# Token-major columns of an input projection as one product over two weight slots

## The chip, the cores and the metric

The kernel runs on one core of one Trainium2 chip. The metric is device microseconds of one execution. Times inside a stage are microseconds from the start of the profiled execution's span. TensorE (PE) multiplies, ScalarE (ACT) and VectorE (DVE) do elementwise work, GpSimd (POOL) helps, SyncE (SP) issues most of the transfers.

## The reference

One layer of a hybrid decoder for a prompt of 1024 tokens and 8 x 8 sample tokens, all in float32. The part that matters is the combined input projection:

```python
def project_mix(x, g, w_in):
    h = rmsnorm(x, g) @ w_in
    parts = []
    start = 0
    for size in IN_SPLITS:
        parts.append(h[..., start:start + size])
        start += size
    return parts
```

D_MODEL is 1024. Ahead of it in the layer stands a SwiGLU; behind it a state-space branch (convolution, scan), a sparse-attention branch, an output projection, memory cross-attention and a second SwiGLU. In the same stage the kernel also projects the 256 memory tokens to keys and values (`mem_kv_proj`).

## The kernel before

Each float32 product is made from three passes in a float32r type: operands are split into a high part (rounded by ScalarE) and a low part (the rest, subtracted by VectorE), and TensorE adds high x high, low x high and high x low into PSUM. Of each input row there are KT = 8 tiles of 128, so one output tile takes 8 x 3 = 24 products, each with its own weight load.

The stage `mix_stage` does the projection. All 1092 token columns of the normalised input (`h_hi`, `h_lo`) stay in SBUF. The weights come in 26 pieces, numbered n in the order of `MIX_PIECES`:
- pieces 0 to 7, "xbc": 128 output columns each, transposed output. The weights are the stationary operand, and three groups of 364 tokens move. Each goes into `stage`, then through a convolution of four taps (the first on ScalarE, the others on VectorE) and a SiLU.
- pieces 8 and 9, "nat": the token-major columns, 288 in two halves of `NAT_PIECE` = 144. Here the activations are stationary and the weights move: 9 token tiles (8 of 128 tokens, one of 68), 24 products of 144 columns each (L1848 to L1850). ScalarE copies each result to `nat` (L1943). Step sizes, gates and values of later stages are read from it.
- pieces 10 to 13 "z" and 14 to 21 "proj": as xbc, without the convolution.
- pieces 22 to 25 "mk", "mk", "mv", "mv": the memory tokens, 24 products of 256 columns for each of the two key pieces, 48 for the two value pieces together with two output tiles.

Pieces 0 and 1 are interleaved by token group while the norm still runs; all others go in order. PSUM has R = 4 slots, used in turn: product group d waits until group d-4 has been taken by ScalarE (`taken`).

The weights have two slots in each of three buffers: `raw` (where SyncE's load lands), `w_hi` and `w_lo`; piece n uses slot n % 2. `split` stands twice: on ScalarE (L1865) it waits for the load and for the products of piece n-2 (`done_at`), then copies `raw` to `w_hi`; on VectorE (L1980) it subtracts into `w_lo`. ScalarE calls `split(n + 2)` right after the last eviction of piece n. SyncE issues the load of piece n once piece n-2 has been split (`sp.wait_ge(lo_ready, n - 1)`), and with some of the loads a store of old window rows (L1779) and one of bias rows (L1785). TensorE waits for `lo_ready` of its piece.

Other work in the same in-order programs: ScalarE and VectorE normalise the memory tokens in steps hung to pieces 2, 3, 5, 7 and 8 to 12 (`mem_work`, `mem_normed`), and compute step sizes at pieces 14 to 16. At the start of the stage ScalarE and VectorE make `h_hi` and `h_lo` of the three token groups one after the other; TensorE's small bucket product (L1816) waits for two small loads.

Of a later stage one line is used for comparison: L1333, the compression, whose moving operand is `pages[:, pages_of(part), kv, r, g, :]`, 25 (or 16) pages of 8 neighbouring values each.

Of the kernel before, what the change touches and what calls it, by code (L numbers as in the profile page):

```python
# [1659 lines left out]
def make_bucket_rows():  # L1660
# [15 lines left out]
MI = MEM_HEADS * HEAD_DIM  # L1676


MIX_PIECES = [("xbc", i) for i in range(XBC)] + [("nat", i) for i in range(NAT // NAT_PIECE)] + \
    [("z", i) for i in range(4)] + [("proj", i) for i in range(PROJ)]  # L1680
MIX_PIECES += [("mk", 0), ("mk", 1), ("mv", 0), ("mv", 1)]

# [4 lines left out]
def mix_stage(core, x, gain, sums_in, h_hi, h_lo, i, o, nat, dt, dta, xc, y, rows, store, tail, x_spill, spilled, rows_stored,  # L1687
# [6 lines left out]
    N = len(pieces)  # L1694
    order = [(n, g) for g in range(GROUPS) for n in range(2)]
    for n in range(2, N):
        order += [(n, u) for u in range({"nat": TOK_TILES, "mk": 1, "mv": MT}.get(pieces[n][0], GROUPS))]
    done_at = [max(d for d, u in enumerate(order) if u[0] == n) + 1 for n in range(N)]
    R = 4
    tap_steps = 2 * (TAPS - 1)  # L1700
    with ExitStack() as ctx:
        sb = lambda name, shape, dt=F32: ctx.enter_context(nc.sbuf_tensor(f"mix_{name}", shape, dt))
        raw = sb("w_raw", [P, 2, KT * NAT_PIECE])
        w_hi, w_lo = (sb(f"w_{part}", [P, 2, KT * NAT_PIECE], F32R) for part in ("hi", "lo"))
        stage = sb("stage", [P, 2, PAD + TP])
        old = sb("conv_old", [P, XBC, DEC_BATCH * PAD])
        sample = sb("conv_sample", [P, XBC, DEC_BATCH, PAD + DEC_SEQ])
# [1 line left out]
        rel, hot = sb("rel", [BUCKETS, NSA_HEADS]), sb("hot", [BUCKETS, ROW_LEN])  # L1709
        bias, win = sb("bias_rows", [NSA_HEADS, ROW_LEN]), sb("win_row", [1, ROW_LEN])  # L1710
        ps = ctx.enter_context(nc.psum_tensor("mix_ps", [P, R, 512], F32))
        landed = [core.sem(f"w_landed_{s}") for s in range(2)]
        hi_ready, lo_ready, ps_ready, taken = map(core.sem, ("w_hi_ready", "w_lo_ready", "ps_ready", "ps_taken"))
        stored = [core.sem(f"stored_{s}") for s in range(2)]
        small_landed, padded, old_ready, first_done, tap_done, xc_ready = map(
# [23 lines left out]

        def weight(part, n, k):  # L1740
            w = width(n)
            return part[:, n % 2, k * w:(k + 1) * w]

        def sums(t):
            return xc[:, t, 0:SEQ], xc[:, t, SEQ:TOKENS].rearrange("p (b t) -> p b t", t=DEC_SEQ)
# [3 lines left out]
        with nc.Block() as block:  # L1749

            @block.sync
            def _(sp):
                def load(n):
                    kind, t = pieces[n]
                    if kind in ("mk", "mv"):
                        source = i["w_mem_kv"][:, :, t * P:(t + 1) * P] if kind == "mk" else \
                            i["w_mem_kv"][:, t * KT // 2:(t + 1) * KT // 2, MI:]
                        sp.dma_start(raw[:, n % 2, 0:KT * P].rearrange("p (k c) -> p k c", c=source.shape[2]), source
                                     ).then_inc(landed[n % 2], 16)
                        return  # L1760
                    first = {"xbc": 0, "z": XBC, "proj": XBC + 4, "nat": 0}[kind]
                    source = i["w_nat"] if kind == "nat" else i["w_mix"]
                    sp.dma_start(raw[:, n % 2, 0:KT * width(n)], source[first + t]).then_inc(landed[n % 2], 16)

                load(0)
                load(1)
                for dst, src in ((cw, i["conv_w"]), (cb, i["conv_b"]), (old, i["conv_state"])):
                    sp.dma_start(dst[:], src).then_inc(small_landed, 16)
                for dst, src in ((dtb, i["dt_bias"]), (alog, i["a_log"])):
                    sp.dma_start(dst[:], src).then_inc(step_landed, 16)  # L1770
                sp.dma_start(rel[:], i["rel_bias"]).then_inc(rel_landed, 16)
                sp.dma_start(hot[:], i["bucket_rows"]).then_inc(rel_landed, 16)
                sp.dma_start(mem, i["mem"]).then_inc(mem_landed, 16)
                sp.dma_start(x_spill, x[:]).then_inc(spilled, 16)
                for n in range(2, N):
                    sp.wait_ge(lo_ready, n - 1)
                    load(n)
                    if 4 <= n < 4 + DEC_BATCH:
                        sp.dma_start(o["win_old"][n - 4:n - 3], i["win_rows"][n - 4:n - 3]).then_inc(win_copied, 16)  # L1779
                    h = n - 6  # L1780
                    if h == 0:
                        sp.wait_ge(filled, 4)
                    if 0 <= h <= NSA_HEADS:
                        row = bias[h:h + 1, :] if h < NSA_HEADS else win[:]
                        sp.dma_start(rows[h:h + 1], row.rearrange("h (o u) -> h o u", o=1).to_broadcast([1, P, ROW_LEN])  # L1785
                                     ).then_inc(rows_stored, 16)
                late_loads(sp)
                for n in range(2 * MT):
                    sp.wait_ge(mem_kept, n + 1)
                    sp.dma_start((o["mem_kt"] if n < MT else o["mem_v"])[:, n % MT, :], mem_rows[n]  # L1790
                                 ).then_inc(mem_stored, 16)
                sp.wait_ge(mem_stored, 16 * 2 * MT)
                sp.wait_ge(spilled, 16)
                sp.wait_ge(rows_stored, 16 * (NSA_HEADS + 1))
# [19 lines left out]
            def _(pe):  # L1814
# [3 lines left out]
                for d, (n, u) in enumerate(order):  # L1818
# [7 lines left out]
                    if kind == "mv":  # L1826
                        pe.wait_ge(norm.rms_ready, GROUPS)
                        tokens = slice(u * P, (u + 1) * P)
                        for k in range(t * KT // 2, (t + 1) * KT // 2):
                            c = slice(k % (KT // 2) * MI, (k % (KT // 2) + 1) * MI)  # L1830
                            mm = passes(pe, sums_in[:, u, 0:MI], mem_hi[:, k, tokens], mem_lo[:, k, tokens],
                                        w_hi[:, n % 2, c], w_lo[:, n % 2, c], k == 0, k == KT - 1)
                        mm.then_inc(ps_ready, 1)
                        continue
                    if d >= R:
                        pe.wait_ge(taken, d - R + 1)
                    for k in range(KT):
                        hi, lo = weight(w_hi, n, k), weight(w_lo, n, k)
                        if kind == "mk":
                            pe.wait_ge(mem_lo_ready, k + 1)  # L1840
                            mm = passes(pe, ps[:, d % R, 0:MEM_TOKENS], hi, lo, mem_hi[:, k, :], mem_lo[:, k, :],
                                        k == 0, k == KT - 1)
                            continue
                        if kind == "nat":
                            rows_of, w = tok_rows(u), NAT_PIECE
                            t = slice(u * P, u * P + rows_of)
                            at = ps[:rows_of, d % R, 0:w]
                            pe.matmul(at, h_hi[:, k, t], hi, start=k == 0, stop=False)  # L1848
                            pe.matmul(at, h_lo[:, k, t], hi, start=False, stop=False)
                            mm = pe.matmul(at, h_hi[:, k, t], lo, start=False, stop=k == KT - 1)  # L1850
                            continue
# [7 lines left out]
            def _(act):  # L1859
                def split(n):  # L1860
                    w = KT * width(n)
                    act.wait_ge(landed[n % 2], n // 2 * 16 + 16)
                    if n >= 2:
                        act.wait_ge(ps_ready, done_at[n - 2])
                    act.activation(w_hi[:, n % 2, 0:w], raw[:, n % 2, 0:w], ACT.Copy).then_inc(hi_ready, 1)  # L1865

                def first_tap(t):
                    if t == 0:
# [42 lines left out]
                def mem_work(n):  # L1911
# [5 lines left out]
                    if n in range(8, 12):  # L1917
                        for k in range(2 * (n - 8), 2 * (n - 7)):
                            mem_round(k)

                norm.scalar(act, [lambda: split(0), lambda: split(1)])
                for d, (n, u) in enumerate(order):
                    kind, t = pieces[n]
# [16 lines left out]
                    if kind == "nat":  # L1940
                        if u == TOK_TILES - 1:
                            act.wait_ge(nat_cleared, 1)
                        act.activation(nat[:tok_rows(u), u, t * NAT_PIECE:(t + 1) * NAT_PIECE],  # L1943
                                       ps[:tok_rows(u), d % R, 0:NAT_PIECE], ACT.Copy).then_inc(taken, 1)
                    elif kind == "z":
                        act.activation(y[:, t, groups(u)], at, ACT.Silu).then_inc(taken, 1)
                    else:
                        if kind == "xbc" and u == GROUPS - 1:
                            c = SEQ - u * TG
                            act.activation(sample[:, t, :, PAD:], at[:, c:c + SAMPLE].rearrange(  # L1950
                                "p (b t) -> p b t", t=DEC_SEQ), ACT.Copy)
                        act.activation(stage[:, n % 2, PAD + u * TG:PAD + (u + 1) * TG], at, ACT.Copy
                                       ).then_inc(taken, 1)
                    if d + 1 < done_at[n]:
                        continue
                    if kind in ("xbc", "proj"):
# [2 lines left out]
                            act.dma_start(tail[t], stage[:, n % 2, SEQ:SEQ + TAIL]).then_inc(stored[n % 2], 16)  # L1959
                        else:  # L1960
                            act.dma_start(store[t], stage[:, n % 2, PAD:]).then_inc(stored[n % 2], 16)
                    if n + 2 < N:
                        split(n + 2)
                    mem_work(n)
                    step_work(n)
                    if kind == "xbc":
                        first_tap(t)
                        if t:
                            silu(t - 1)
                    if n == XBC:  # L1970
                        silu(XBC - 1)
                for s in range(2):
                    act.wait_ge(stored[s], 16 * (XBC + PROJ) // 2)
# [2 lines left out]
            def _(dve):  # L1976
                def split(n):
                    w = KT * width(n)
                    dve.wait_ge(hi_ready, n + 1)
                    dve.tensor_tensor(w_lo[:, n % 2, 0:w], raw[:, n % 2, 0:w], w_hi[:, n % 2, 0:w].bitcast(F32),  # L1980
                                      ALU.subtract).then_inc(lo_ready, 1)

                def taps(t):
                    a, s = sums(t)
# [1872 lines left out]
```

## Time and profile before

| | |
|---|---|
| median of 3 runs | 2855.14 us (2852.42 to 2857.01) |
| span of the profiled execution | 2849.8 us; of this execution only the span is known |
| TensorE busy | 2632.0 us, 92% of the span |
| VectorE, ScalarE busy | 1587.1 and 1004.0 us |
| mean granted clock of TensorE | 0.948 |
| this stage | about 797 to 1124 us of the span |

The span goes from the first to the last instruction; the runs are timed from outside, so they are some us longer. "PE busy" counts a product from its start to its modelled end, and products overlap: what one of many costs is read from the distance between starts. A granted clock of 1.00 is full speed.

### The profile page before, as it was taken

To read this page: it belongs to the slowest core of one execution; us is meant where nothing else is said; L and a number is where in the kernel's file an instruction comes from. 1 tells how busy PE (TensorE), PEld (TensorE's weight loads), DVE (VectorE), ACT (ScalarE), POOL (GpSimd) and SP (SyncE) were. 2 spreads that over 40 slices of the span, in tenths; PEclk is the share of its full clock that TensorE was granted. 3 is DMA by queue.
4 is the path that set the end of the run, shared out by engine and by line. 5 is a ranking of instruction groups with operands and counts; after the bars stand their busy time and mean duration, and the time that the engine had idled before them with its cause. 6 is when DMAs were issued, how large, how long until landed. Compare 5 with 4: busy or idle time off the path is not lost. (4 is left out here: it accounts for less than half of the span.)

```text
span 2849.8 us, 46940 instructions
## 1 busy us (share of the span) xinstructions
PE 2632.0 (92%) x18766; PEld 2480.5 (87%) x18766; DVE 1587.1 (56%) x2908; ACT 1004.0 (35%) x2116; POOL 172.1 (6%) x226
## 2 busy tenths in 40 slices
PE   6999999999979998999699997797779999999998
PEld 6999999999979998798566774697669999999997
DVE  7766666544264111343467763665586666665434
ACT  6333333411144222221256662344453333332112
POOL 0000000000100000110200003130200000000002
PEclk9999999999989999899589998898989999999999
DMA  3222222522035324130310005303012222233221
GB/s 102 76 80 73 81 75 73 195 77 77 1 137 111 42 76 148 58 99 12 97 30 23 9 1 194 122 12 106 16 42 82 75 76 84 69 118 127 77 77 63
DMA packets 121994, 220.26 MB, mean 77 GB/s; under 512 B 12835, under 2 KB 76755, under 8 KB 120243
## 3 DMA queue, kind: packets, MB, share of 16 engines
q1 hardware_dynamic: 115922, 201.51, 22.3%
q10 hardware_dynamic: 2880, 9.07, 0.8%
q0 software_dynamic: 2976, 6.68, 0.7%
q8 instruction: 150, 2.46, 0.4%
q14 instruction: 66, 0.53, 0.1%
HBM read 170.80 MB, written 48.24 MB: 77 GB/s over the span
## 5 line engine op out<-in xcount | busy, mean ns | idle before, releaser
L684 PE MATMUL ffn_gate_up<-ffn_h_hi,ffn_w 128*128 128x272 f32 x1912 | 558.7, 292 | 47.3 <-DVE ffn_w L842 33.6
L685 PE MATMUL ffn_gate_up<-ffn_h_lo,ffn_w 128*128 128x272 f32 x1912 | 556.8, 291 | 0.0
L686 PE MATMUL ffn_gate_up<-ffn_h_hi,ffn_w 128*128 128x272 f32 x1912 | 556.1, 291 | 0.0
L684 PEld LDWEIGHTS ffn_gate_up<-ffn_h_hi,ffn_w 128*128 128x128 f32 x1912 | 363.9, 190 | 51.2 <-DVE ffn_h_lo L837 20.4
L686 PEld LDWEIGHTS ffn_gate_up<-ffn_h_hi,ffn_w 128*128 128x128 f32 x1912 | 363.9, 190 | 0.0
L685 PEld LDWEIGHTS ffn_gate_up<-ffn_h_lo,ffn_w 128*128 128x128 f32 x1912 | 363.7, 190 | 0.0
L1044 DVE SCALAR_TENSOR_TENSOR x<-ffn_down,x 128x364 f32<-128x364 f32 (+1 forms) x240 | 126.6, 535 | 309.9 <-PE ffn_down L256 309.9
L842 DVE TENSOR_TENSOR ffn_w<-ffn_w_raw,ffn_w 128x512 fp32r<-128x512 f32 x264 | 181.1, 687 | 97.0 <-ACT ffn_w L550 96.8
L550 ACT ACTIVATE ffn_w<-ffn_w_raw 128x512 fp32r<-128x512 f32 x264 | 159.9, 624 | 91.8 <-PE ffn_down L686 75.6
L254 PE MATMUL mix_ps<-h_mix_hi,mix_w_hi 128*128 128x364 f32 x480 | 162.7, 339 | 7.9 <-issue 5.1
L684 PE MATMUL ffn_down<-ffn_h_hi,ffn_w 128*128 128x272 f32 x552 | 162.5, 294 | 7.5 <-DVE ffn_w L842 5.9
L685 PE MATMUL ffn_down<-ffn_h_lo,ffn_w 128*128 128x272 f32 x552 | 161.0, 292 | 0.0
L255 PE MATMUL mix_ps<-h_mix_lo,mix_w_hi 128*128 128x364 f32 x480 | 160.9, 335 | 0.0
L686 PE MATMUL ffn_down<-ffn_h_hi,ffn_w 128*128 128x272 f32 x552 | 160.7, 291 | 0.0
L256 PE MATMUL mix_ps<-h_mix_hi,mix_w_lo 128*128 128x364 f32 x480 | 160.6, 335 | 0.0
L1980 DVE TENSOR_TENSOR mix_w_lo<-mix_w_raw,mix_w_hi 128x1024 fp32r<-128x1024 f32 (+1 forms) x26 | 32.1, 1233 | 196.9 <-ACT mix_w_hi L1865 196.9
L1333 PE MATMUL ssd_hid_ps<-ssd_pages,ssd_cmp_w 128*128 128x128 f32 (+1 forms) x1024 | 141.3, 297 | 0.0
L1333 PEld LDWEIGHTS ssd_hid_ps<-ssd_pages,ssd_cmp_w 128*128 128x128 f32 x1024 | 134.2, 195 | 2.4
L2472 DVE TENSOR_REDUCE pn_neg_max<-pn_s_ps 128x1 f32<-128x640 f32 (+7 forms) x128 | 90.4, 707 | 78.5 <-PE pn_s_ps L2297 42.5
L661 ACT ACTIVATE ffn_h_hi<-ffn_h_raw 128x1088 fp32r<-128x1088 f32 x44 | 48.7, 1107 | 232.9 <-DMA ffn_h_raw<-scratch_ffn_act 232.9
L594 ACT ACTIVATE ffn_sums<-ffn_sums 128x544 f32<-128x544 f32 x88 | 58.0, 659 | 203.6 <-DVE ffn_sums L897 203.6
L254 PE MATMUL ffn_down<-ffn_h_hi 128*128 128x364 f32 (+1 forms) x384 | 126.2, 329 | 0.0
(532 smaller groups left out, 6370.3 us busy)
## 6 DMA issues: line engine op xcount, KB each, us to landing
ffn_w_raw<-in_w_ffn_in SPq DMA_DIRECT2D x88, 512.0 KB, 3.9
scratch_ffn_act<-ffn_prod SPq DMA_DIRECT2D x88, 272.0 KB, 2.6
ffn_h_raw<-scratch_ffn_act SPq DMA_DIRECT2D x44, 544.0 KB, 7.4
mix_w_raw<-in_w_mix SPq DMA_DIRECT2D x20, 512.0 KB, 3.4
ffn_h_raw<-in_w_ffn_out SPq DMA_DIRECT2D x16, 512.0 KB, 9.1
ssd_pages<-in_cmp_pages SPq DMA_DIRECT2D x64, 128.0 KB, 2.1
ffn_w_sum<-in_w_ffn_out SPq DMA_DIRECT2D x14, 512.0 KB, 11.3
scratch_x<-x SPq DMA_DIRECT2D x1, 4368.0 KB, 17.7
```

The source lines that it names most:

```text
L254: pe.matmul(out, w_hi, x_hi, start=start, stop=False)
L255: pe.matmul(out, w_hi, x_lo, start=False, stop=False)
L256: return pe.matmul(out, w_lo, x_hi, start=False, stop=stop)
L550: act.activation(w[:, a, 0, :], fresh(a), ACT.Copy).then_inc(w_hi_ready, 1)
L594: act.activation(gate_view(u), gate_view(u), ACT.Silu).then_inc(gate_done, 1)
L684: pe.matmul(out, hi, x_hi, start=start, stop=False, skip_group_check=chained)
L685: pe.matmul(out, hi, x_lo, start=False, stop=False, skip_group_check=chained)
L686: mm = pe.matmul(out, lo, x_hi, start=False, stop=stop, skip_group_check=chained)
L842: dve.tensor_tensor(w[:, a, 1, :], fresh(a), w[:, a, 0, :].bitcast(F32), ALU.subtract).then_inc(w_ready, 1)
L1044: dve.scalar_tensor_tensor(xT[:, t, cols], dn_bank(d), 0.5, xT[:, t, cols], ALU.mult, ALU.add).then_inc(dn_added, 1)
L1333: mm = pe.matmul(hp[j % 2][:, 1 - later:1 - later + w].rearrange("p (b n) -> p b n", n=PAGES), w1s[:, kv, k, hh * P:(hh + 1) * P], pages[: ...
L2472: m = dve.tensor_reduce(neg_max[:, u % 2, 0:1], s[:, 0:w], AX_X, ALU.max, negate=True)
```

## The change

The two nat halves become one product of 288 moving columns. Their weights lie in two slots that are not neighbours, so the moving operand is two runs of 144 columns (slots 0 and 2 of three). For this the halves are loaded in the order second, first, so that piece 8 has slot 2 and piece 9 slot 0. Both must be split before the first product; the splits of pieces 9 and 10 move to fixed places in ScalarE's order (after group 0 of piece 7 and after token tile 2). The eviction takes 288 columns at once.

The buffers change too. There are three slots in place of two, and `raw` and `w_lo` are now the same memory, under two types (`in_two_types`): the low part is subtracted in place. So a load may start only when the products of the piece that had the slot, n-3, are done. ScalarE's `split` no longer waits for products. Three loads, not two, are issued at the start.

```diff
+NAT_FIRST, NAT_LAST, W_SLOTS = XBC, XBC + 1, 3
+MIX_PIECES = [("xbc", i) for i in range(XBC)] + [("nat", 1), ("nat", 0)] + \
...
     for n in range(2, N):
-        order += [(n, u) for u in range({"nat": TOK_TILES, "mk": 1, "mv": MT}.get(pieces[n][0], GROUPS))]
-    done_at = [max(d for d, u in enumerate(order) if u[0] == n) + 1 for n in range(N)]
+        if n != NAT_FIRST:
+            order += [(n, u) for u in range({"nat": TOK_TILES, "mk": 1, "mv": MT}.get(pieces[n][0], GROUPS))]
+    done_at = [max(d for d, u in enumerate(order) if u[0] == max(n, NAT_LAST if n == NAT_FIRST else 0)) + 1
+               for n in range(N)]
...
-        raw = sb("w_raw", [P, 2, KT * NAT_PIECE])
-        w_hi, w_lo = (sb(f"w_{part}", [P, 2, KT * NAT_PIECE], F32R) for part in ("hi", "lo"))
+        w_hi = sb("w_hi", [P, W_SLOTS, KT * NAT_PIECE], F32R)
+        raw, w_lo = in_two_types(nc, ctx, "mix_w_lo", [P, W_SLOTS, KT * NAT_PIECE])
...
+        def nat_weight(part, k):
+
+            low, high = NAT_LAST % W_SLOTS, NAT_FIRST % W_SLOTS
+            return part[:, low:high + 1:high - low, k * NAT_PIECE:(k + 1) * NAT_PIECE]
...
-                load(0)
-                load(1)
+                for n in range(W_SLOTS):
+                    load(n)
...
-                for n in range(2, N):
-                    sp.wait_ge(lo_ready, n - 1)
+                for n in range(W_SLOTS, N):
+                    sp.wait_ge(ps_ready, done_at[n - W_SLOTS])
                     load(n)
...
                         if kind == "nat":
-                            rows_of, w = tok_rows(u), NAT_PIECE
+                            rows_of = tok_rows(u)
                             t = slice(u * P, u * P + rows_of)
-                            at = ps[:rows_of, d % R, 0:w]
+                            at = ps[:rows_of, d % R, 0:NAT].rearrange("p (s c) -> p s c", s=2)
...
                 def split(n):
                     w = KT * width(n)
-                    act.wait_ge(landed[n % 2], n // 2 * 16 + 16)
-                    if n >= 2:
-                        act.wait_ge(ps_ready, done_at[n - 2])
-                    act.activation(w_hi[:, n % 2, 0:w], raw[:, n % 2, 0:w], ACT.Copy).then_inc(hi_ready, 1)
+                    act.wait_ge(landed[n % W_SLOTS], n // W_SLOTS * 16 + 16)
+                    act.activation(w_hi[:, n % W_SLOTS, 0:w], raw[:, n % W_SLOTS, 0:w], ACT.Copy).then_inc(hi_ready, 1)
...
+                early_splits = {(NAT_FIRST - 1, 0): NAT_LAST, (NAT_LAST, 2): NAT_LAST + 1}
...
-                        act.activation(nat[:tok_rows(u), u, t * NAT_PIECE:(t + 1) * NAT_PIECE],
-                                       ps[:tok_rows(u), d % R, 0:NAT_PIECE], ACT.Copy).then_inc(taken, 1)
+                        act.activation(nat[:tok_rows(u), u, :], ps[:tok_rows(u), d % R, 0:NAT], ACT.Copy
+                                       ).then_inc(taken, 1)
...
+                    if (n, u) in early_splits:
+                        split(early_splits[n, u])
...
-                    if n + 2 < N:
-                        split(n + 2)
-                    mem_work(n)
-                    step_work(n)
+                    for m in ((NAT_FIRST, NAT_LAST) if kind == "nat" else (n,)):
+                        if m + 2 < N and m + 2 not in early_splits.values():
+                            split(m + 2)
+                        mem_work(m)
+                        step_work(m)
```

## Rows read from the trace of the kernel before

**Rows 1.** The page's first part: busy time, share of the span, instructions.

```profile
span 2849.8 us, 46940 instructions
PE 2632.0 (92%) x18766; PEld 2480.5 (87%) x18766; DVE 1587.1 (56%) x2908; ACT 1004.0 (35%) x2116; POOL 172.1 (6%) x226
```

**Rows 2.** TensorE by stretches: from:to, length, busy, products started, granted clock, transfers.

```profile
core 0: us, PE busy (x), PEclk, DMA share, GB/s
100.00:150.00 50.00, 50.00 (x399) 1.00 0.25 81
918.30:964.50 46.20, 46.20 (x434) 1.00 0.32 45
1050.00:1108.00 58.00, 58.00 (x351) 1.00 0.27 93
1108.00:1125.00 17.00, 12.54 (x101) 0.99 0.28 96
```

**Rows 3.** Timeline of TensorE, token-major stretch: start, duration, line, operands.

```profile
918.44 0.23 PE L1848 MATMUL mix_ps<-mix_w_hi,h_mix_hi 128*128 128x144 f32 x1
...
939.83 0.23 PE L1848 MATMUL mix_ps<-mix_w_hi,h_mix_hi 128*68 128x144 f32 x1
...
941.46 0.27 PE L1848 MATMUL mix_ps<-mix_w_hi,h_mix_hi 128*128 128x144 f32 x1
...
964.51 0.38 PE L254 MATMUL mix_ps<-h_mix_hi,mix_w_hi 128*128 128x364 f32 x1
```

**Rows 4.** Timeline of TensorE: first memory projection (24 products), compression (32 each).

```profile
1108.32 0.28 PE L254 MATMUL mix_ps<-mixed_r,mix_w_hi 128*128 128x256 f32 x1
...
1111.03 0.28 PE L256 MATMUL mix_ps<-mixed_r,mix_w_lo 128*128 128x256 f32 x1
...
1155.86 5.68 PE L1333 MATMUL ssd_hid_ps<-ssd_pages,ssd_cmp_w 128*128 128x200 f32 x32
...
1218.12 3.84 PE L1333 MATMUL ssd_hid_ps<-ssd_pages,ssd_cmp_w 128*128 128x128 f32 x32
```

**Rows 5.** Transfers issued in 790 to 1125: size of one, us to landing.

```profile
mix_w_raw<-in_w_mix SPq DMA_DIRECT2D x20, 512.0 KB, 3.4
...
scratch_bias_rows<-mix_bias_rows SPq DMA_DIRECT2D x8, 200.0 KB, 9.2
mix_w_raw<-in_w_nat SPq DMA_DIRECT2D x2, 576.0 KB, 3.8
```

**Rows 6.** Timeline around the last xbc pieces: idle before and its releaser in brackets.

```profile
906.66 0.23 ACT L1950 ACTIVATE mix_conv_sample<-mix_ps 128x64 f32<-128x64 f32 x1 [3.46 <-PE mix_ps L256]
...
911.26 0.46 ACT L1952 ACTIVATE mix_stage<-mix_ps 128x364 f32<-128x364 f32 x1
...
914.62 0.28 DVE L1991 SCALAR_TENSOR_TENSOR x<-mix_conv_sample,mix_conv_w,x 128x64 f32<-128x64 f32 x1
...
920.89 1.36 DVE L1980 TENSOR_TENSOR mix_w_lo<-mix_w_raw,mix_w_hi 128x1152 fp32r<-128x1152 f32 x1 [6.00 <-ACT mix_w_hi L1865]
```

**Rows 7.** Timeline of the memory projections: last load, its rounding, first products of values.

```profile
1111.81 0.39 SPq L1758 DMA_DIRECT2D mix_w_raw<-in_w_mem_kv  x1
...
1114.76 0.28 PE L254 MATMUL ffn_gate_up<-mix_w_hi,mixed_r 128*128 128x256 f32 x1
...
1115.87 1.06 ACT L1865 ACTIVATE mix_w_hi<-mix_w_raw 128x1024 fp32r<-128x1024 f32 x1 [0.52 <-DMA mix_w_raw<-in_w_mem_kv]
...
1118.24 0.38 PE L254 MATMUL ffn_gate_up<-mix_w_hi,mixed_r 128*128 128x256 f32 x1 [0.49 <-DVE mix_w_lo L1980]
```

**Rows 8.** Timeline of the stage's start.

```profile
797.10 0.81 SPq L1763 DMA_DIRECT2D mix_w_raw<-in_w_mix  x2
...
800.77 1.06 ACT L1865 ACTIVATE mix_w_hi<-mix_w_raw 128x1024 fp32r<-128x1024 f32 x1 [1.80 <-DMA mix_w_raw<-in_w_mix]
...
803.44 1.50 PE L1816 MATMUL ffn_gate_up<-mix_hot,mix_rel 32*8 32x400 f32 x2 [7.56 <-DMA mix_hot<-in_bucket_rows]
...
835.27 0.64 PE L254 MATMUL mix_ps<-h_mix_hi,mix_w_hi 128*128 128x364 f32 x1 [5.11 <-issue]
```

More of the change, by code:

```diff
@@ L1676 @@
 MI = MEM_HEADS * HEAD_DIM
-MIX_PIECES = [("xbc", i) for i in range(XBC)] + [("nat", i) for i in range(NAT // NAT_PIECE)] + \
+NAT_FIRST, NAT_LAST, W_SLOTS = XBC, XBC + 1, 3
+MIX_PIECES = [("xbc", i) for i in range(XBC)] + [("nat", 1), ("nat", 0)] + \
     [("z", i) for i in range(4)] + [("proj", i) for i in range(PROJ)]
@@ L1711, in mix_stage @@
         ps = ctx.enter_context(nc.psum_tensor("mix_ps", [P, R, 512], F32))
-        landed = [core.sem(f"w_landed_{s}") for s in range(2)]
+        landed = [core.sem(f"w_landed_{s}") for s in range(W_SLOTS)]
         hi_ready, lo_ready, ps_ready, taken = map(core.sem, ("w_hi_ready", "w_lo_ready", "ps_ready", "ps_taken"))
@@ L1741, in weight @@
             w = width(n)
-            return part[:, n % 2, k * w:(k + 1) * w]
+            return part[:, n % W_SLOTS, k * w:(k + 1) * w]
+        def nat_weight(part, k):
+            low, high = NAT_LAST % W_SLOTS, NAT_FIRST % W_SLOTS
+            return part[:, low:high + 1:high - low, k * NAT_PIECE:(k + 1) * NAT_PIECE]
         def sums(t):
@@ L1757, in load @@
                             i["w_mem_kv"][:, t * KT // 2:(t + 1) * KT // 2, MI:]
-                        sp.dma_start(raw[:, n % 2, 0:KT * P].rearrange("p (k c) -> p k c", c=source.shape[2]), source
-                                     ).then_inc(landed[n % 2], 16)
+                        sp.dma_start(raw[:, n % W_SLOTS, 0:KT * P].rearrange("p (k c) -> p k c", c=source.shape[2]),
+                                     source).then_inc(landed[n % W_SLOTS], 16)
                         return
@@ L1762, in load @@
                     source = i["w_nat"] if kind == "nat" else i["w_mix"]
-                    sp.dma_start(raw[:, n % 2, 0:KT * width(n)], source[first + t]).then_inc(landed[n % 2], 16)
-                load(0)
-                load(1)
+                    sp.dma_start(raw[:, n % W_SLOTS, 0:KT * width(n)], source[first + t]
+                                 ).then_inc(landed[n % W_SLOTS], 16)
+                for n in range(W_SLOTS):
+                    load(n)
                 for dst, src in ((cw, i["conv_w"]), (cb, i["conv_b"]), (old, i["conv_state"])):
@@ L1831, in _ @@
                             mm = passes(pe, sums_in[:, u, 0:MI], mem_hi[:, k, tokens], mem_lo[:, k, tokens],
-                                        w_hi[:, n % 2, c], w_lo[:, n % 2, c], k == 0, k == KT - 1)
+                                        w_hi[:, n % W_SLOTS, c], w_lo[:, n % W_SLOTS, c], k == 0, k == KT - 1)
                         mm.then_inc(ps_ready, 1)
@@ L1837, in _ @@
                     for k in range(KT):
-                        hi, lo = weight(w_hi, n, k), weight(w_lo, n, k)
+                        if kind == "nat":
+                            hi, lo = nat_weight(w_hi, k), nat_weight(w_lo, k)
+                        else:
+                            hi, lo = weight(w_hi, n, k), weight(w_lo, n, k)
                         if kind == "mk":
@@ L1969, in _ @@
                             silu(t - 1)
-                    if n == XBC:
+                    if kind == "nat":
                         silu(XBC - 1)
@@ L1979, in split @@
                     dve.wait_ge(hi_ready, n + 1)
-                    dve.tensor_tensor(w_lo[:, n % 2, 0:w], raw[:, n % 2, 0:w], w_hi[:, n % 2, 0:w].bitcast(F32),
-                                      ALU.subtract).then_inc(lo_ready, 1)
+                    dve.tensor_tensor(w_lo[:, n % W_SLOTS, 0:w], raw[:, n % W_SLOTS, 0:w],
+                                      w_hi[:, n % W_SLOTS, 0:w].bitcast(F32), ALU.subtract).then_inc(lo_ready, 1)
                 def taps(t):
```

## The prediction

> **What bounds the kernel now.** I read the page's totals first: TensorE is busy 2632.0 of 2849.8 us [rows 1], so a stage is shortened mainly by giving TensorE less to do in it. Next the busy time by stretches, with the granted clock [rows 2]. The token-major products fill 918.3 to 964.5 with TensorE busy in all 46.20 us, and the later column pieces fill 1050 to 1108 in the same way; the granted clock is 1.00 in both, the 2.4 GHz level. Nobody else holds the stage up in these stretches: ScalarE sits idle 3.46 us for a product before it can take it [rows 6]. So time removed from TensorE between about 845 and 1108 comes off the end, unless a wait grows in its place. Only at the two ends of the stage does TensorE wait: at the start for ScalarE, which rounds the normalised input and frees no PSUM slot until then (TensorE goes on at 835.27 after 5.11 us idle [rows 8]), and in the memory projections after 1108, where it is busy 12.54 of 17 us [rows 2].
>
> Third, the timeline of TensorE in the token-major stretch, by starts [rows 3]. From 918.44 to 939.83 stand 8 token tiles of 24 products: 21.39/192 = 0.1114 us each. The ninth tile has 68 tokens, and its 24 products of the same 144 columns take 1.63/24 = 0.0679 us. The moving operand is the same in both, the stationary one is 128 or 68 columns wide: so a full tile is paced by loading its weights (the activations), not by its 144 moving columns. Both pieces together go from 918.44 to 964.51, 46.07 us for 432 products.
>
> **The change, part by part.**
>
> *Products.* 432 become 216, each with one weight load and 288 moving columns. No row has 288 columns, so I interpolate: 272 columns cost 50/399 = 0.1253 us and 364 cost 58/351 = 0.1652 us, both with full 128-column loads [rows 2]. The slope is 0.0399/92 = 0.000434 us per column, which gives 0.1253 + 16 x 0.000434 = 0.1322 us at 288. From below, 256 columns take 2.71/23 = 0.1178 us [rows 4], and the slope from the 68-token tile (0.0679 at 144) is 0.000446: 0.1321, the same. This is above the 0.1114 of a load, so the load goes under cover and streaming sets the pace, in the 68-token tile too. 216 x 0.1322 = 28.6 us in place of 46.07: **17.5 us less**. The lower end is the price of 272 columns, 216 x 0.1253 = 27.1 us, 19.0 less.
>
> Row and rule part here on the size. The rows give 0.1253 us at 272 columns. The Trainium skill (TensorE: Matmul & The Clock Gate, Back-to-back issue gap) has a warm gap of N/2.4 + 2.5 ns, which is 115.8 ns at 272 and 122.5 at 288; as an estimate from that page the stretch would take 26.5 us and 19.6 would be saved. The row at 272 is 8% above the rule, so the sum goes by the rows.
>
> *Two runs.* The moving operand is now two runs of 144 columns in weight slots 0 and 2. The trace has no such operand. The nearest is the compression product, whose 200 columns lie in 25 runs of 8: (5.68 - 0.28)/31 = 0.174 us, the last one's own 0.28 taken off [rows 4], where the line above gives 0.094 for 200 columns in one run. Charged by breaks that is 0.080/24 = 3.3 ns a break, so 216 x 3.3 ns = 0.7 us here; the other end is nothing. A run of 144 is nearer to one piece than to runs of 8: I take 0 and keep 0.7 for the range (the reading by columns is a rival below).
>
> *Three slots.* ScalarE's rounding no longer waits for the products of two pieces before, since a third slot is there; but it stands at the same place of ScalarE's order, after the eviction of the piece two before, and so is not earlier. The load of piece n used to follow the split of piece n-2; now SyncE waits for the last product of piece n-3, because the low part lies where the raw weights landed. For the long pieces that is later by most of a piece, 3 x 24 x 0.1652 = 11.9 us, but the rounding that needs it comes one whole piece after the issue, and a load lands in 3.4 to 3.8 us [rows 5]: nothing. Stores that go with load n (old window rows, bias rows) move later with it; what reads them is in later stages.
>
> *Into the token-major piece.* It needs both splits before its first product, where before it needed one. Piece 6 ends at about 906.6 [rows 6]; the load of the second half is issued then and lands by 910.4. ScalarE rounds it after the first eviction of piece 7 (911.7) in about 1.06 x 1152/1024 = 1.2 us. VectorE is in the convolution until 914.9, then subtracts for 1.36 us [rows 6]: ready at 916.3, 2.1 us ahead of 918.44. Cost 0; behind it only the next convolution taps move by 1.36 us. If the load took 9.2 us, as bias-row stores do [rows 5], the ready time would be about 919.5, a stall of 1 us.
>
> *Out of it.* It ends at 918.44 + 28.6 = 947.0. The next piece's split has been done inside it (after its third tile). SyncE holds the loads of the two pieces after that until 947.0: landed 950.4, split by 952.8 (2.37 us from rounding to product, [rows 7]), needed at 947.0 + 11.9 = 958.9. ScalarE stands in that wait for some 3 us with evictions queued behind it; four PSUM slots carry TensorE to 947.0 + 4 x 3.96 = 962.8. VectorE stands in the memory norm from about 932 until ScalarE rounds its first tile at 947; nothing else is due. Cost 0, with 6 us of cover.
>
> *The memory projections.* These pieces are short, so "three pieces before" is close. In times of before: the third one's load is now issued when piece 21 ends, some 0.2 after the first projection product starts at 1108.32 [rows 4], and lands, as the fourth's does now (1111.81 to 1115.87 [rows 7]), in 4.06 us: 1112.6, ready 2.37 later at 1115.0, where it starts at 1114.76 now. Late by 0.2. The fourth is issued at the end of the first projection, 1111.03 + 0.28 = 1111.3, 0.5 earlier than now: ready 1117.7, and its predecessor ends at 1115.0 + 2.8 = 1117.8; it starts at 1118.24 now. **0.4 less**; the bounds are 0.5 less and, if the two loads in flight slow each other by as much as one landing, 3.6 more.
>
> *Start.* A third load goes ahead of the small ones. Load 0 gates the norm chain; with one load behind it, it landed in 3.67 us (797.10 to 800.77 [rows 8]) against a median of 3.4 [rows 5], so another behind costs at most 0.3: I take **0.3 more**. The small bucket product, now at 803.44, moves too, but TensorE is paced by the norm until 835.
>
> Evictions become 9 in place of 18, on an engine that waits: 0. The subtraction writes over its own input: same instruction, 0.
>
> **Sum** against the profiled execution: 2849.8 - 17.5 - 0.4 + 0.3 = 2832.2 us of span. The median of the runs is 5.3 above that span, and only the span of the profiled execution is known, so I move the median: 2855.14 - 17.6 = **2837.5 us**.
>
> **Rivals.**
> *The two runs stream slowly* (slower than before). If the 0.174 us of the scattered operand is a rate and not a price per break, it is 0.87 ns a column, 288 x 0.87 = 0.25 us, and 216 x 0.25 = 54 us: 8 us longer, 2863. It decides where a product costs over 46.07/216 = 0.213 us. For it: the row exists. Against: its 128-column form, in runs of 8 too, takes (3.84 - 0.28)/31 = 0.115 us, hardly over a load. Chance 0.05.
> *Load and stream do not overlap* (the change halves nothing that is free). Then 0.1114 + 0.1322 = 0.2436 us a product, 52.6 us, 2861.5. The Trainium skill (same page, The mechanism) has weight loads overlapping products in flight only where the row groups differ, which full-height loads never do. Against it: at 272 columns 0.1253 us are measured, only 0.014 more than a load alone. Chance 0.03.
> *Late loads give some back*: at the projections (up to 3.6 us), into the token-major piece (1 us). 2838.5 to 2843. For it: two loads now fly together. Chance 0.10.
>
> **How the numbers follow.** The forecast has 0.80; 0.02 is for what I don't see. The range takes the price of 272 columns, the 0.7 of the breaks, the late loads and the spread of the runs shown (2.7 below, 1.9 above the median): 2834 to 2843. A difference of 0.2%, 5.7 us, is about what can be told from no change. Faster 0.91: forecast, late loads and half the unseen. Slower 0.07: the first two rivals, below the 0.08 they hold since an effect half their size would still be near no change. Same 0.02.
>
> **What would show it.** Right: 216 products of 288 columns 0.132 us apart, about 28.6 us from first to last, no TensorE idle at either border, the granted clock still 1.00, the fourth projection starting when the third ends. Wrong: a spacing near 0.25 us; a wait of TensorE for a split at the first token-major product or at the second piece behind it; a stage end that comes back by several us after 1108.

## The result and the profile after

The changed kernel takes 2837.14 us (median of 4 runs, 2835.47 to 2837.77), the kernel before 2856.07 us in the same series (4 runs): the ratio is 0.9941, with an interval of 0.9927 to 0.9954, so 13 to 21 us less. The forecast was 2837.5 us.

The profiled execution took 2835.47 us; its span and totals, to be held against [rows 1]:

```profile
span 2833.8 us, 46465 instructions
PE 2610.4 (92%) x18550; PEld 2455.0 (87%) x18550; DVE 1586.6 (56%) x2908; ACT 1003.1 (35%) x2107; POOL 171.7 (6%) x226
```

The 216 products and 9 evictions are gone, TensorE is busy 21.6 us less, and nobody else has more to do. TensorE by stretches (from:to, length, busy with products started, granted clock, transfers), as in [rows 2]:

```profile
core 0: us, PE busy (x), PEclk, DMA share, GB/s
100.00:150.00 50.00, 50.00 (x399) 1.00 0.25 81
916.90:945.60 28.70, 28.70 (x218) 1.00 0.25 46
1031.00:1089.00 58.00, 58.00 (x350) 1.00 0.29 94
1089.00:1105.80 16.80, 12.58 (x100) 0.98 0.40 127
```

Other stages' products and those of the later pieces run as before. The token-major stretch has TensorE busy from end to end at a granted clock of 1.00, the 2.4 GHz level, and is shorter. Its timeline (start, duration, line, operands), as in [rows 3]:

```profile
916.98 0.30 PE L1860 MATMUL mix_ps<-mix_w_hi,h_mix_hi 128*128 128x288 f32 x1
...
942.47 0.29 PE L1860 MATMUL mix_ps<-mix_w_hi,h_mix_hi 128*68 128x288 f32 x1
945.63 0.33 PE L254 MATMUL mix_ps<-h_mix_hi,mix_w_hi 128*128 128x364 f32 x1
```

From 916.98 to 945.63 are 28.65 us, where there were 46.07: 17.42 us less. Eight full tiles take 25.49/192 = 0.1328 us a product, the tile of 68 tokens 3.16/24 = 0.1317. With 144 columns these were 0.1114 and 0.0679 [rows 3]; now the full and the short tile cost nearly the same, which is how one sees that the columns set the pace and no longer the weight load.

**The borders.** The first five rows of this timeline lie before the token-major piece and answer to [rows 6], the others lie behind it (in brackets: idle before, and its releaser):

```profile
905.19 0.34 SPq L1771 DMA_DIRECT2D mix_w_lo<-in_w_nat  x1
906.20 1.17 ACT L1875 ACTIVATE mix_w_hi<-mix_w_lo 128x1152 fp32r<-128x1152 f32 x1 [0.42 <-ACT mix_stage L1963]
907.40 1.36 DVE L1994 TENSOR_TENSOR mix_w_lo_r<-mix_w_lo,mix_w_hi 128x1152 fp32r<-128x1152 f32 x1 [4.32 <-ACT mix_w_hi L1875]
910.10 1.16 ACT L1875 ACTIVATE mix_w_hi<-mix_w_lo 128x1152 fp32r<-128x1152 f32 x1
913.30 1.35 DVE L1994 TENSOR_TENSOR mix_w_lo_r<-mix_w_lo,mix_w_hi 128x1152 fp32r<-128x1152 f32 x1
...
945.82 0.33 SPq L1771 DMA_DIRECT2D mix_w_lo<-in_w_mix  x1
948.96 1.06 ACT L1875 ACTIVATE mix_w_hi<-mix_w_lo 128x1024 fp32r<-128x1024 f32 x1 [2.11 <-DMA mix_w_lo<-in_w_mix]
950.05 1.23 DVE L1994 TENSOR_TENSOR mix_w_lo_r<-mix_w_lo,mix_w_hi 128x1024 fp32r<-128x1024 f32 x1 [3.06 <-ACT mix_w_hi L1875]
```

Into the piece, the second split is done at 913.30 + 1.35 = 914.65, 2.3 us ahead of the first product. Out of it, the load held back to the end is issued at 945.82, ScalarE stands 2.11 us for it, and the split is done at 951.28, while the piece that needs it starts at 945.63 + 11.9 = 957.5: 6.2 us to spare. TensorE's rows show no idle time from 900 to 960.

**The end of the stage**, the memory projections, answering to [rows 4, 7]:

```profile
1089.39 0.28 PE L254 MATMUL mix_ps<-mixed_r,mix_w_hi 128*128 128x256 f32 x1
...
1089.58 3.21 SPq L1766 DMA_DIRECT2D mix_w_lo<-in_w_mem_kv  x2
...
1093.86 1.06 ACT L1875 ACTIVATE mix_w_hi<-mix_w_lo 128x1024 fp32r<-128x1024 f32 x1 [1.06 <-DMA mix_w_lo<-in_w_mem_kv]
...
1096.23 0.39 PE L254 MATMUL ffn_gate_up<-mix_w_hi,mixed_r 128*128 128x256 f32 x1 [0.29 <-DVE mix_w_lo_r L1994]
...
1097.02 1.06 ACT L1875 ACTIVATE mix_w_hi<-mix_w_lo 128x1024 fp32r<-128x1024 f32 x1 [0.65 <-DMA mix_w_lo<-in_w_mem_kv]
...
1102.12 0.28 PE L256 MATMUL ffn_gate_up<-mix_w_hi,mixed_r 128*128 128x256 f32 x1
```

ScalarE now waits for both last loads (1.06 and 0.65 us). The third projection starts 6.84 us after the first, 6.44 before; the fourth 10.00 after it, 9.92 before [rows 4, 7]. The fourth does not start when the third's products end, as the prediction expected: VectorE finishes its split only at 1099.34, and it starts at 1099.39, some 0.2 us late.

**The start**, answering to [rows 8]:

```profile
796.22 1.28 SPq L1771 DMA_DIRECT2D mix_w_lo<-in_w_mix  x3
...
800.20 1.06 ACT L1875 ACTIVATE mix_w_hi<-mix_w_lo 128x1024 fp32r<-128x1024 f32 x1 [2.11 <-DMA mix_w_lo<-in_w_mix]
...
805.55 1.50 PE L1825 MATMUL ffn_gate_up<-mix_hot,mix_rel 32*8 32x400 f32 x2 [10.55 <-DMA mix_hot<-in_bucket_rows]
```

The first rounding begins 3.98 us after the loads' issue, 3.67 before: 0.31 later.

**The stage against the rest.** The stage can be measured by itself, from ScalarE's table load at its start to the first product of the next stage (L1361). These are timeline starts of six profiled executions; three are the changed kernel, and the other two kernels come below.

| execution | from | to | stage | span | span less stage |
|---|---|---|---|---|---|
| before | 797.11 | 1124.67 | 327.6 | 2849.8 | 2522.2 |
| slots alone (e1) | 797.33 | 1125.1 | 327.8 | 2853.5 | 2525.7 |
| changed | 796.23 | 1105.83 | 309.6 | 2833.8 | 2524.2 |
| changed (e2) | 796.02 | 1105.4 | 309.4 | 2834.2 | 2524.8 |
| changed (e8) | 795.89 | 1105.7 | 309.8 | 2837.2 | 2527.4 |
| early evictions (e7) | 797.26 | 1101.3 | 304.0 | 2827.6 | 2523.6 |

The stage is 18.0 us shorter, the same to 0.4 us in three executions. What lies outside it differs by 5 us among executions without any difference in code there; that the first pair's spans differ by 16.0 rather than 18.0 is of this kind, and no cause for it was looked for.

### The profile page after: what moved, and what is told of

The parts are those of the page before. It is cut to its first block and busy times, and to the rows that moved or that the text cites. A ratio compares the mean times of both kernels' runs of the same rounds, so it can differ in the third digit from the quotient of the medians.

```text
span 2833.8 us, 46465 instructions
## 1 busy us (share of the span) xinstructions
PE 2610.4 (92%) x18550; PEld 2455.0 (87%) x18550; DVE 1586.6 (56%) x2908; ACT 1003.1 (35%) x2107; POOL 171.7 (6%) x226
## 5 line engine op out<-in xcount | busy, mean ns | idle before, releaser
L256 PE MATMUL mix_ps<-h_mix_hi,mix_w_lo_r 128*128 128x364 f32 x480 | 159.3, 332 | 0.0
L256 PE MATMUL ffn_down<-ffn_h_hi,ffn_h_lo 128*128 128x364 f32 (+1 forms) x384 | 126.1, 328 | 0.0
```

The source lines that it names most:

```text
L256: return pe.matmul(out, w_lo, x_hi, start=False, stop=stop)
```

## The experiments

**The slots without the wide product.** Is the gain that of the products, or of the third slot and the moved splits? Everything of the change stays, but the two halves are multiplied one after the other:

```diff
-                            pe.matmul(at, h_hi[:, k, t], hi, start=k == 0, stop=False)
-                            pe.matmul(at, h_lo[:, k, t], hi, start=False, stop=False)
-                            mm = pe.matmul(at, h_hi[:, k, t], lo, start=False, stop=k == KT - 1)
+                            if k:
+                                continue
+                            for half in range(2):
+                                for j in range(KT):
+                                    hi, lo = (nat_weight(w, j)[:, half, :] for w in (w_hi, w_lo))
+                                    out = at[:, half, :]
+                                    pe.matmul(out, h_hi[:, j, t], hi, start=j == 0, stop=False)
+                                    pe.matmul(out, h_lo[:, j, t], hi, start=False, stop=False)
+                                    mm = pe.matmul(out, h_hi[:, j, t], lo, start=False, stop=j == KT - 1)
```

> The changed kernel with its three slots, but each product of 288 columns made as two of 144, so 432 products and 432 weight loads again. If halving the weight loads is the whole gain, the token-major stretch goes back from 28.65 us to about 46.1 (8 tiles x 48 x 0.1114 us and 48 x 0.0679), and the kernel to the time before: ratio to before between 0.998 and 1.002. If the slots or the order of loads brought part of the gain, the time stays below before by that part.

Measured: 2853.35 us, ratio 1.000 (0.999 to 1.001). The timeline of TensorE:

```profile
918.72 0.23 PE L1866 MATMUL mix_ps<-mix_w_hi,h_mix_hi 128*128 128x144 f32 x1
...
964.80 0.38 PE L254 MATMUL mix_ps<-h_mix_hi,mix_w_hi 128*128 128x364 f32 x1
```

46.08 us, to 0.01 the stretch of before. The slots, the loads and the moved splits are worth nothing within the interval; the gain comes from making one product of two, so that one load serves 288 columns. That it is the load and not the mere number of products shows in the tile of 68 tokens, whose shorter load did not set the pace: there two times 1.63 us before [rows 3] became 3.16.

**The changed kernel beside it**, unedited, on the same chip:

> The changed kernel again, on the same chip as the halves, for a comparison on the same runs: ratio to before 0.994, 17 to 18 us less; the token-major stretch 28.6 us.

Measured: 2835.73 us, ratio 0.9935 (0.9918 to 0.9952), stretch 28.65 us again (916.52 to 945.17).

**Breaks in the moving operand.** The prediction had a price of 3.3 ns a break from the compression row [rows 4]. Here the moving operand is read in 36 runs of 8, then in 18 of 16, with the same columns in another order (the eviction puts them back):

```diff
-            return part[:, low:high + 1:high - low, k * NAT_PIECE:(k + 1) * NAT_PIECE]
+            return part[:, low:high + 1:high - low, k * NAT_PIECE:(k + 1) * NAT_PIECE].rearrange(
+                "p s (a c) -> p a s c", c=8)
...
```

> The changed kernel with the 288 moving columns read in 36 runs of 8, alternately from the two slots; the eviction puts them back in order. Price per break (3.3 ns): 0.132 + 34 x 0.0033 = 0.245 us a product, stretch 53 us. Half rate for runs of 8: 0.25 us a product, 54 us. These two agree here; if runs cost nothing, 28.6 us stay.

> The same with 18 runs of 16. Price per break: 0.132 + 16 x 0.0033 = 0.185 us a product, stretch 40 us. If only runs under 16 values are slow, so that a run of 16 streams at full rate: 0.132 us, 28.6 us.

Measured, one run each: 2836.77 and 2832.28 us. The stretch from its first product to the next piece, with runs of 8:

```profile
917.52 0.30 PE L1861 MATMUL mix_ps<-mix_w_hi,h_mix_hi 128*128 128x288 f32 x1
...
947.32 0.33 PE L254 MATMUL mix_ps<-h_mix_hi,mix_w_hi 128*128 128x364 f32 x1
```

and with runs of 16:

```profile
917.21 0.29 PE L1861 MATMUL mix_ps<-mix_w_hi,h_mix_hi 128*128 128x288 f32 x1
...
946.44 0.33 PE L254 MATMUL mix_ps<-h_mix_hi,mix_w_hi 128*128 128x364 f32 x1
```

29.80 and 29.23 us. Against 28.65 with one break per product, 34 more breaks cost 1.15/216 = 5.3 ns a product and 16 more cost 2.7 ns: 0.16 and 0.17 ns a break. It is a price per break, and twenty times smaller than the one read from the compression. So that row was dear for another reason.

**Plain float32.** The compression differs in one more thing: its operands are float32, those here float32r. The operands of the token-major products are read as plain float32, with the same values:

```diff
-                            hi, lo = nat_weight(w_hi, k), nat_weight(w_lo, k)
+                            hi, lo = (nat_weight(w, k).bitcast(F32) for w in (w_hi, w_lo))
...
+                            a_hi, a_lo = (a[:, k, t].bitcast(F32) for a in (h_hi, h_lo))
...
```

> The changed kernel with the token-major operands, moving and stationary, read as plain float32 in place of the float32r type. If the 0.174 us of the compression product comes from its plain type, which its operands have, a product of 288 columns costs 0.24 to 0.25 us and the stretch 52 to 54 us. If it comes from its page strides or its output, 28.6 us stay.

Measured, one run: 2912.32 us. TensorE at the first products, and where the next piece starts:

```profile
916.80 0.65 PE L1861 MATMUL mix_ps<-mix_w_hi,h_mix_hi 128*128 128x288 f32 x2
917.28 0.65 PE L1862 MATMUL mix_ps<-mix_w_hi,h_mix_lo 128*128 128x288 f32 x2
...
1021.34 0.55 PE L254 MATMUL mix_ps<-h_mix_hi,mix_w_hi 128*128 128x364 f32 x1
```

The "x2" is the point: each product written in the code is two instructions of TensorE, 104.54/216 = 0.484 us for both, 0.242 each, 0.84 ns a column. The type was the cause, but the amount expected was off by two, since the compression row had been read as 32 products where it is 16 of two instructions. Put together, 200 columns at 0.84 ns and 24 breaks at 0.16 make 0.172 us; the row gave 0.174.

**Without the early splits.** What are the two covers worth? The splits go back to the end of the piece two before:

```diff
-                early_splits = {(NAT_FIRST - 1, 0): NAT_LAST, (NAT_LAST, 2): NAT_LAST + 1}
+                early_splits = {}
```

> The changed kernel with the splits of pieces 9 and 10 at their old places, after the last eviction of the piece two before. By the arithmetic of cover: into the token-major piece ScalarE could round only at about 918.2 and VectorE subtract by 920.7, where TensorE wants to start at 917.0: 3.7 us of TensorE idle. Out of it: rounding at 946.2, low part at 948.5, wanted at 945.6: 2.9 us idle. Together 6 to 7 us longer than the changed kernel, and more where the granted clock falls in the idle time. Rival, that ScalarE and VectorE have slack there anyway: under 1 us.

Measured, one run: 2843.04 us. TensorE at the two borders:

```profile
921.32 0.40 PE L1860 MATMUL mix_ps<-mix_w_hi,h_mix_hi 128*128 128x288 f32 x1 [3.65 <-DVE mix_w_lo_r L1994]
...
954.54 0.43 PE L254 MATMUL mix_ps<-h_mix_hi,mix_w_hi 128*128 128x364 f32 x1 [2.77 <-DVE mix_w_lo_r L1994]
```

and its stretches around the first:

```profile
917.00:921.00 4.00, 0.67 (x5) 1.00 0.73 260
921.00:925.00 4.00, 3.68 (x18) 0.66 0.73 45
925.00:930.00 5.00, 5.00 (x37) 0.93 0.23 12
```

Both waits appear where the splits were due, 6.4 us together. There is a second price: after the 3.65 us idle the granted clock is 0.66, then 0.93, and the products from 921.32 to the last at 951.48 take some 1.6 us longer than 28.65 allows. The stage, measured as in the table, is 1115.0 - 796.5 = 318.5 us, 8.9 more than that of the changed kernel; the two waits and the slower products are 8.0 of it, and the rest was not traced. Neither wait is for a load: in both ScalarE rounds right behind its last eviction of the piece before, at 918.71 and 952.11, without waiting for a transfer. The moved splits bring nothing by themselves (the first experiment), but without them nearly half of the 18.0 us would be given back.

**Early evictions.** The prediction reads TensorE's idle time at the start of the stage as a wait for PSUM slots that ScalarE, busy with the norm, does not free. If so, two evictions put ahead of the third token group's rounding remove it:

```diff
+                def first_evictions():
+                    for d in range(2):
+                        act.wait_ge(ps_ready, d + 1)
+                        act.activation(stage[:, d, PAD:PAD + TG], ps[:, d, :TG], ACT.Copy).then_inc(taken, 1)
+
-                norm.scalar(act, [lambda: split(0), lambda: split(1)])
+                norm.scalar(act, [lambda: split(0), lambda: split(1), first_evictions])
                 for d, (n, u) in enumerate(order):
+                    if d < 2:
+                        continue
```

> The changed kernel, and ScalarE takes the first two product groups (pieces 0 and 1 of token group 0) before it rounds the third token group, while it waits for VectorE's reciprocal. If TensorE's idle time ahead of its third group is a wait for a free PSUM slot, that idle time of 6.3 us goes, the group runs with the arriving tiles, the granted clock does not fall, and 5 to 6 us come off: 0.992 of before. If it waits for the normalised tiles themselves, under 1 us.

> The changed kernel on the same chip, to set the early evictions against: 0.994 of before.

Measured on one chip: 2829.26 us (2828.31 to 2833.45), ratio 0.9919 (0.9907 to 0.9932), and for the changed kernel 2834.51 (2829.11 to 2838.82), ratio 0.9930 (0.9917 to 0.9942). TensorE's stretches with the change alone, in the first profile after:

```profile
825.00:830.00 5.00, 3.27 (x20) 1.00 0.00 0
830.00:834.60 4.60, 0.01 (x1) 0.74 0.00 0
834.60:838.00 3.40, 3.40 (x11) 0.50 0.00 0
838.00:842.00 4.00, 4.00 (x22) 0.87 0.07 10
```

and with the early evictions:

```profile
825.00:830.00 5.00, 5.00 (x31) 1.00 0.00 0
830.00:834.60 4.60, 3.21 (x13) 1.00 0.00 0
834.60:838.00 3.40, 3.33 (x19) 1.00 0.27 71
838.00:842.00 4.00, 4.00 (x26) 1.00 0.47 139
```

The hole is gone; TensorE now waits 0.2 to 0.3 us at a time for each tile of the norm. With it goes the fall of the clock behind the hole: 11 products started in 834.6 to 838 at a granted clock of 0.50 (the 1.2 GHz level), 19 at 1.00. The stage takes 304.0 us in place of 309.8 in the run beside it. By the stage this is the fastest version. Its median is 5.3 us below the changed kernel's, much as the stage says, though the intervals of the two ratios overlap.

## Why the prediction held, and where a step missed

*Products: right.* Forecast 0.1322 us and 28.6 us in place of 46.07; measured 0.1326 and 28.65. Interpolating between two measured widths of the same kind of product (full load, float32r) gave the price to 0.3%. The rule that the prediction took from the Trainium skill (TensorE: Matmul & The Clock Gate, Back-to-back issue gap), with its estimate of 122.5 ns and 26.5 us, is not borne out here: the products stand 0.1326 us apart, as the row at 272 columns already suggested. That section gives the rule for an isolated product; for a stream of load and product pairs, which is what runs here, it has spacings of about 81 ns at 128 columns and 131 ns at 512. The rows of this case lie above these too: 0.1652 us at 364 columns [rows 2].

*Load under stream: right.* The rival of 0.2436 us a product is refuted by 0.1326. The sentence of the Trainium skill on which it leaned (TensorE: Matmul & The Clock Gate, The mechanism), that weight loads overlap products in flight only where the row groups differ, does not hold for these full-height loads: a load (0.1114) and a stream would not fit in 0.1326 one after the other. The same section also has loads pulled ahead where they target a background weight buffer; that would fit, but no run here shows the buffer.

*Two runs: the value right, its bound and a rival without a basis.* The step that failed is "charged by breaks that is 3.3 ns a break". It priced one difference (runs) from a row that differed in two (runs and type), and took instructions for products. Its comparison of 0.094 us for 200 columns in one run also leaves out that a full load alone paces 0.1114. The runs of 8 and 16 give 0.16 ns a break, so the two runs here cost 216 x 0.16 = 0.03 us and not up to 0.7; the plain float32 products show where the 0.174 us come from. The rival of 54 us, in which those were a rate of scattered columns, falls with it: even 36 runs leave the stretch at 29.80.

*Into and out of the piece: right.* Cover forecast 2.1 and 6 us, found 2.3 and 6.2. The borders are free because of the two early splits: without them TensorE stood 6.4 us, for the splits and not for the loads that SyncE holds back. The bound of 1 us for a load of 9.2 us does not follow from the prediction's own terms: 906.6 + 9.2 + 1.2 + 1.36 = 918.4, in time for 918.44.

*The memory projections: mis-sized, with the sign wrong.* The term was 0.4 less, measured by the last projection product it is 0.1 more (12.73 us after the first, 12.63 before). The third's load was issued as forecast, 0.2 after the first projection starts. What failed is the landing, taken as 4.06 us for both: the third's load was issued at 1089.58 and let ScalarE go at 1093.86, 4.28 us later, and the fourth's, issued at 1092.41 as forecast (3.0 us after the first projection starts), let it go at 1097.02, 4.61 us later. So the third projection starts 6.84 us after the first and not 6.7, and the fourth 10.00 and not 9.5. The median landing of all four of these loads rose from 4.2 us before to 5.2:

```profile
mix_w_lo<-in_w_mem_kv SPq DMA_DIRECT2D x4, 512.0 KB, 5.2
```

(transfers issued in 790 to 1106 of the changed kernel, size of one and median to landing). The prediction had this, "two loads in flight slow each other", as an upper bound of 3.6; about 0.5 of it came. Whether the loads slow each other or the other transfers of this stretch do it was not separated: the share of the DMA engines there rose from 0.28 [rows 2] to 0.40.

*Start: right*, 0.31 later against 0.3. Of this 0.2 is left where TensorE takes up the third token group (38.37 us after the start, 38.16 before). From there to the first token-major product it is 0.8 less, 82.38 us against 83.17, with the same products: in the second stretch behind the hole (838 to 842 above) 22 products start at a granted clock of 0.87, where the kernel before had 18 at 0.65:

```profile
838.67:842.67 4.00, 4.00 (x18) 0.65 0.00 0
```

Four more products of 0.1652 us are 0.7 of the 0.8. This is luck and not the change: in the same 4 us, behind the same hole and with the same code up to there, the run with the slots alone had 18 products at 0.66, runs of 8 had 18 at 0.68, and plain float32 26 at 1.00. What decides it was not found.

*Sum.* Forecast -17.6 for the stage; measured -0.6 to the first token-major product, -17.4 in it, 0.0 behind it, -18.0 in all. The projections came out 0.5 dearer than forecast, and the start 0.9 cheaper, by the clock; both are less than 0.2% of the time and they offset each other. Without the luck of the clock, 0.8, the stage would be some 17.2 us shorter. That the median came out 0.4 us from the forecast is closer than the runs of one kernel agree (2835.47 to 2837.77), and is luck too.

## What to carry to other kernels

When products with few moving columns are spaced by their weight load, join neighbours into one product until the columns set the pace; the price of the joined product comes from interpolating rows of the same type, and a break in the moving operand, at 0.16 ns, does not stand in the way. Before a row is used as a price, compare everything in which it differs from the case (type, runs, instructions per product), and count how many instructions one line of code became. Where a product needs two pieces at once, look where their splits stand in an engine's order: moving two of them kept 8 us of the stage. And where a change holds loads back, ask what hides each landing: behind pieces of 11.9 us there were 6.2 us to spare, behind projections of 2.8 us about 0.5 us was lost.

## What the runs showed of the hardware

- Plain float32 products are two instructions each, 0.484 us for 288 columns, where float32r takes 0.1326: 3.65 times.
- A break in the float32r moving operand costs 0.16 to 0.17 ns (runs of 8 and of 16).
- A weight load of 128 columns that paces products at 0.1114 us when 144 columns move goes under the stream of 288 columns: 0.1326 us apart.
- An idle stretch of TensorE can cost more than its length. Without the early splits, the granted clock was 0.66 over the 4 us behind 3.65 us without products, and stayed at 1.00 behind 2.77 us. At the stage's start it was 0.50 over the 3.4 us behind the hole (5.11 us before, 6.32 with the change; 0.57 in the run with plain float32), and over the next 4 us 0.65 before and 0.66 to 1.00 in other executions.
